# Four layer norms with a provisional centre subtracted under the product, and the remaining mean added afterwards by VectorE

**Profile.** One profiled execution on the slowest core, in us unless ns is written; L12 is line 12 of the kernel. 1 busy time (PEld: TensorE's weight loads), 2 busy tenths in 40 slices (PEclk: granted clock), 3 DMA queues, 4 the chain that ended last, 5 costly groups with the idle time before them and its releaser, 6 DMA issues.

```text
span 3209.7 us, 35331 instructions
## 1 busy us (share of the span) xinstructions
PE 3158.5 (98%) x14125; PEld 2526.7 (79%) x14125; DVE 1529.8 (48%) x2243; ACT 1113.5 (35%) x1711; POOL 94.8 (3%) x73
## 2 busy tenths in 40 slices
PE   8989999999999999999999999999999999999998
PEld 6748888886688888877888878887877888778886
DVE  5575766265557742554424343323554424443322
ACT  3354443223544432334323242222344323243222
POOL 1001000000010000000000100001000000100000
PEclk9999999999999999999999999999999999999999
DMA  5302232342022233312232323322412233223331
GB/s 186 113 10 89 92 105 89 102 133 91 12 94 92 94 103 112 112 50 75 79 99 86 104 70 97 98 94 97 118 53 66 86 98 92 92 76 95 99 95 56
DMA packets 86339, 289.33 MB, mean 90 GB/s; under 512 B 11304, under 2 KB 11320, under 8 KB 85920
## 3 DMA queue, kind: packets, MB, share of 16 engines
q1 hardware_dynamic: 83584, 278.96, 27.8%
q0 software_dynamic: 1440, 6.00, 0.5%
q10 hardware_dynamic: 1152, 2.10, 0.2%
HBM read 272.33 MB, written 2.10 MB: 86 GB/s over the span
## 4 chain that ended last, share of the span: by engine, by line
PE 94%; DVE 2%; ACT 2%; issue 1%; POOL 0%; DMA 0%; ACTq 0%; POOLq 0%; DVEq 0%
PE banks L357 77%; PE banks L384 8%; PE banks L629 2%; PE banks L400 1%; PE banks L406 1%; PE banks L608 1%; PE banks L451 1%; PE banks L475 1%; PE banks L420 1%; PE banks L463 1%; PE banks L655 0%; PE banks L681 0%; ACT prob_e L768 0%; DVE prob_e L1188 0%; DMA x_resid<-x_fm 0%
## 5 line engine op out<-in xcount | busy, mean ns | idle before, releaser
L1103 DVE TENSOR_TENSOR w_lo<-w_raw,w_hi 128x1024 fp32r<-128x1024 f32 (+1 forms) x512 | 621.1, 1223 | 991.5 <-ACT w_hi L720 989.9
L720 ACT ACTIVATE w_hi<-w_raw 128x1024 fp32r<-128x1024 f32 (+1 forms) x512 | 527.2, 1041 | 917.9 <-PE banks L357 840.0
L357 PE MATMUL banks<-h_hi,w_hi 128*128 128x512 f32 x2432 | 754.4, 391 | 10.6 <-DVE h_lo L1131 10.6
L357 PE MATMUL banks<-h_lo,w_hi 128*128 128x512 f32 x2432 | 751.1, 390 | 0.0
L357 PE MATMUL banks<-h_hi,w_lo 128*128 128x512 f32 x2432 | 750.4, 390 | 0.0
L357 PEld LDWEIGHTS banks<-h_hi,w_hi 128*128 128x128 f32 x2432 | 456.1, 188 | 106.8 <-issue 13.6
L357 PEld LDWEIGHTS banks<-h_lo,w_hi 128*128 128x128 f32 x2432 | 458.1, 188 | 95.9
L357 PEld LDWEIGHTS banks<-h_hi,w_lo 128*128 128x128 f32 x2432 | 457.8, 188 | 95.5
L357 PE MATMUL banks<-hid_hi,w_lo 128*128 128x512 f32 x704 | 216.8, 389 | 0.0
L357 PE MATMUL banks<-hid_lo,w_hi 128*128 128x512 f32 x704 | 216.7, 389 | 0.0
L357 PE MATMUL banks<-hid_hi,w_hi 128*128 128x512 f32 x704 | 216.7, 389 | 0.0
(11 more groups left out here) (247 smaller groups left out, 3002.4 us busy)
## 6 DMA issues: line engine op xcount, KB each, us to landing
w_raw<-weights SPq DMA_DIRECT2D x496, 512.0 KB, 3.5
scratch<-scratch SPq DMA_DIRECT2D x128, 64.0 KB, 2.0
w_raw<-weights SPq DMA_DIRECT2D x16, 256.0 KB, 2.6
scratch<-scratch SPq DMA_DIRECT2D x32, 128.0 KB, 2.3
x_resid<-x_fm ACTq DMA_DIRECT2D x8, 256.0 KB, 10.1
decay<-tables POOLq DMA_DIRECT2D x2, 1024.0 KB, 6.2
y_fm<-x_resid SPq DMA_DIRECT2D x8, 256.0 KB, 2.2
rope<-tables POOLq DMA_DIRECT2D x2, 512.0 KB, 4.3
```

What stands on the lines that cost most here:

```text
L357: mm = e.matmul(bank[b][:, :], wt[:, k, j * P:(j + 1) * P], a[:, kt, :], start=kt == 0 and step == 0, stop=kt == k_tiles - 1 and step == 2)
L720: e.activation(m.w_hi[u % HL][:, 0:n], m.raw[u % RAW][:, 0:n], ACT.Copy).then_inc(*mark("w_hi", u))
L1103: e.tensor_tensor(m.w_lo[u % HL][:, 0:n], m.raw[u % RAW][:, 0:n], f32(m.w_hi[u % HL][:, 0:n]), ALU.subtract).then_inc(*mark("w_lo", u))
```

**Old kernel.**

| | before |
|---|---|
| median of 3 runs (lowest to highest) | 3207.04 us (3206.68 to 3213.76) |
| profiled execution, its own time | 3211.49 us |
| its span in the trace | 3209.7 us |
| PE busy | 3158.5 us, 98% of the span |
| DVE / ACT / POOL busy | 1529.8 / 1113.5 / 94.8 us |
| share of the chain that ended last: PE | 94%, of it L357 (the products) 77% |
| filler matmuls of L400 (`keep_clock`) | 165 |

**Task.**

```python
def _layer_norm(x, g, b):
    xf = x.astype(jnp.float32)
    mu = xf.mean(-1, keepdims=True)
    var = jnp.square(xf - mu).mean(-1, keepdims=True)
    return ((xf - mu) * lax.rsqrt(var + NORM_EPS_2) * g.astype(jnp.float32) + b.astype(jnp.float32)).astype(x.dtype)
...
def second_block(x, w_in, ...):
    for l in range(DEPTH):
        proj = x @ w_in[l]
        ...
        mix = (gate_a * y_ret + gate_b * y_ml) @ w_out[l]
        x = _layer_norm(DEEPNORM_ALPHA * x + mix, ln1_g[l], ln1_b[l])

        gu = x @ w_gate_up[l]
        hidden = jax.nn.silu(gu[..., :D_FF_2]) * gu[..., D_FF_2:]
        x = _layer_norm(DEEPNORM_ALPHA * x + hidden @ w_down[l], ln2_g[l], ln2_b[l])
    return x
```

**Change tried.** (1) Under the product before the norm, GpSimd sums tiles 0 to 3 of x; after the first unit of the third panel TensorE makes one matmul of that sum with ones, ScalarE writes it times -2/1024 as a provisional centre, and VectorE adds it to tiles 0 to 3 at once and to tiles 4 to 7 before their products arrive. Squares of these centred tiles are taken as they come. (2) In the last unit of the product, tile 6 gets all its matmuls before tile 7. (3) Behind the product, both the sum and the sum of squares are taken as columns per token; variance is mean of squares less squared mean; the remaining mean is spread to a bank and added by VectorE to each of the 8 tiles (`recentred`), two ahead of the first scaling, the rest between the scalings. Each scaling now writes to x in place, and the shifted x is written after h_lo. The table of the root function is loaded earlier, under the product. The fillers of a layer norm go from 10 + 8 + 9 + 12 to 1 + 2 + 6, those at the RMS norm from 9 and 12 to 3 and 6.

```diff
+                if split_end and panel == tiles // 2 - 1 and kt + nk == k_tiles:
+                    for j, b in enumerate(banks):
+                        for k in range(nk):
+                            for step, (wt, a) in enumerate(((wh, hi), (wh, lo), (wl, hi))):
+                                mm = e.matmul(bank[b][:, :], wt[:, k, j * P:(j + 1) * P], a[:, kt + k, :],
+                                              start=False, stop=k == nk - 1 and step == 2)
+                        mm.then_inc(*mark("gemm", ("tile", st, f0 + j), *[("unit", u)] * j))
+                    break
...
+                if in_third and panel == 2:
+                    in_third()
+                    in_third = None
...
+    def token_sums(b, tile, first, last):
+        for tb in range(TB):
+            mm = e.matmul(bank[b][:, tb:tb + 1], tile[:, tb * P:(tb + 1) * P], m.ones[:, 0:1],
+                          start=first and tb == 0, stop=last, skip_group_check=True)
+        return mm
...
-        gemm_fm("dn" + tag, DT, FT, m.hid_hi[int(tag)], m.hid_lo[int(tag)], ("hid_hi", "hid_lo", tag), lambda f: ("x_new", ("dn" + tag, f)))
+        gemm_fm("dn" + tag, DT, FT, m.hid_hi[int(tag)], m.hid_lo[int(tag)], ("hid_hi", "hid_lo", tag), lambda f: ("x_new", ("dn" + tag, f)),
+                in_third=None if conv else lambda: centre("r" + str(int(tag) - 1), "dn" + tag), split_end=tag != "0")
+
+    def centre(st, gemm):
+        w.wait_ge(*after("tally", (gemm, 3)))
+        bank_is_free(SUM)
+        e.matmul(bank[SUM][:, :], m.ones[:, :], m.tally[:, :], start=True, stop=True).then_inc(*mark("x_sum", st))
+        freed[SUM] = ("centre", st)

...
     flush_squares("r0")
-    keep_clock(9)
+    keep_clock(3)
     spread_inverse("r0")
     freed[SPREAD] = ("x_normed", ("r0", DT - 1))
-    keep_clock(12)
-
-    def layer_norm(st, last, clock_after):
-        w.wait_ge(*after("tally", (last, ON_POOL - 1)))
+    keep_clock(6)
+
+    def layer_norm(st, gemm, clock_after):
+        w.wait_ge(*after("sq_pool", (st, 5)))
+        bank_is_free(SUMSQ)
+        token_sums(SUMSQ, m.scr[0], True, False)
+        w.wait_ge(*after("tally", (gemm, 6)))
+        bank_is_free(SPREAD)
+        token_sums(SPREAD, m.tally, True, False)
+        w.wait_ge(*after("centred_sq", (st, 6)))
+        token_sums(SUMSQ, m.scr[1], False, False)
+        w.wait_ge(*after("x_new", (gemm, 7)))
+        token_sums(SPREAD, m.x[:, 7, :], False, True).then_inc(*mark("sumsq", (st, "sum")))
+        keep_clock(1)
+        w.wait_ge(*after("centred_sq", (st, 7)))
+        token_sums(SUMSQ, m.scr[2], False, True).then_inc(*mark("sumsq", (st, "squares")))
+        freed[SUMSQ] = ("var", st)
+        freed[SPREAD] = ("mean_sq", st)
+        w.wait_ge(*after("mean", st))
         bank_is_free(SUM)
-        e.matmul(bank[SUM][:, :], m.ones[:, :], m.tally[:, :], start=True, stop=False)
-        for f in (6, 7):
-            w.wait_ge(*after("x_new", (last, f)))
-            mm = e.matmul(bank[SUM][:, :], m.ones[:, :], m.x[:, f, :], start=False, stop=f == 7)
-        mm.then_inc(*mark("x_sum", st))
-        keep_clock(10)
-        squares = m.scr + [m.r_bc, m.tally]
-        for n, (f, flow) in enumerate(((3, "centred_sq"), (0, "sq_pool"), (4, "sq_dve"), (6, "sq_dve"))):
-            keep_clock(2)
-            w.wait_ge(*after(flow, (st, f)))
-            sum_square(squares[f], n == 0, n == 3, (st, f))
-        freed[SUM] = ("centred", (st, DT - 1))
-        freed[SUMSQ] = ("root", st)
-        keep_clock(9)
+        spread_columns(SUM, 212).then_inc(*mark("mean_row", st))
+        freed[SUM] = ("recentred", (st, DT - 1))
+        keep_clock(2)
         spread_inverse(st)
         freed[SPREAD] = ("x_normed", (st, DT - 1))
         if clock_after:
-            keep_clock(12)
+            keep_clock(6)

...
-        gemm_fm("wo" + L, DT, DT, m.mix_hi[layer], m.mix_lo[layer], ("mix_hi", "mix_lo", L), lambda f: ("x_new", ("wo" + L, f)))
+        gemm_fm("wo" + L, DT, DT, m.mix_hi[layer], m.mix_lo[layer], ("mix_hi", "mix_lo", L), lambda f: ("x_new", ("wo" + L, f)),
+                in_third=lambda: centre("u" + L, "wo" + L), split_end=True)
...
+    def load_root_table():
+        e.activation(stats[:, 248:249], m.ones[:, 0:1], ACT.Sqrt)
+
     def residual(gemm, st, k_tiles, gain, beside=None):
         for tiles in walk.fm(DT, k_tiles, beside=beside):
+            if not gain and tiles[0][0] == DT - 2:
+                load_root_table()
...
-    def layer_norm(st, gain, shift, split):
-        squares = scr + [m.r_bc, m.tally]
+
+    def layer_norm(st, gemm, k_tiles, shift, split):
+        def centre():
+            load_root_table()
+            w.wait_ge(*after("x_sum", st))
+            e.activation(m.r_bc[:, :], bank[SUM][:, :], ACT.Copy, scale=-2.0 / D).then_inc(*mark("centre", st))
+
+        def centred_square(f, s):
+            e.activation(scr[s][:, :], m.x[:, f, :], ACT.Square).then_inc(*mark("centred_sq", (st, f)))
+
+        for tiles in walk.fm(DT, k_tiles, in_third=centre):
+            if tiles[0][0] == 4:
+                for f in range(4):
+                    w.wait_ge(*after("centred", (st, f)))
+                    centred_square(f, f)
+        for f in (4, 5):
+            w.wait_ge(*after("x_new", (gemm, f)))
+            centred_square(f, f)
+        for f in (6, 7):
+            w.wait_ge(*after("x_new", (gemm, f)))
+            w.wait_ge(*after("sq_pool", (st, f - 5)))
+            centred_square(f, f - 5)
+        w.wait_ge(*after("sumsq", (st, "sum")))
+        e.activation(stats[:, 212:216], bank[SPREAD][:, 0:TB], ACT.Copy, scale=-1.0 / D).then_inc(*mark("mean", st))
+        e.activation(stats[:, 216:220], bank[SPREAD][:, 0:TB], ACT.Square, scale=1.0 / D).then_inc(*mark("mean_sq", st))
+        w.wait_ge(*after("var", st))
+        e.activation(stats[:, 208:212], stats[:, 220:224], ACT.Sqrt, bias=m.eps[:, 1:2]).then_inc(*mark("root", st))
+        if split:
+            for f in range(DT):
+                w.wait_ge(*after("x_normed", (st, f)))
+                e.activation(m.h_hi[:, f, :], m.x[:, f, :], ACT.Identity, bias=m.p(shift, f)).then_inc(*mark("h_hi", (st, f)))
         for f in range(DT):
-            w.wait_ge(*after("centred", (st, f)))
-            e.activation(squares[f][:, :], m.x[:, f, :], ACT.Square).then_inc(*mark("centred_sq", (st, f)))
-        root(st, 1, (st, 6))
-        for f in range(DT):
-            w.wait_ge(*after("x_normed", (st, f)))
-            if split:
-                e.activation(m.h_hi[:, f, :], scr[f % 4][:, :], ACT.Identity,
-                             bias=m.p(shift, f)).then_inc(*mark("h_hi", (st, f)))
-            e.activation(m.x[:, f, :], scr[f % 4][:, :], ACT.Identity, bias=m.p(shift, f)).then_inc(*mark("x_shifted", (st, f)))
+            w.wait_ge(*after("h_lo" if split else "x_normed", (st, f)))
+            e.activation(m.x[:, f, :], m.x[:, f, :], ACT.Identity, bias=m.p(shift, f)).then_inc(*mark("x_shifted", (st, f)))

...
+    def centred_residual(gemm, st, k_tiles):
+        def centre():
+            w.wait_ge(*after("centre", st))
+            for f in range(4):
+                w.wait_ge(*after("x_new", (gemm, f)))
+                e.tensor_tensor(m.x[:, f, :], m.x[:, f, :], m.r_bc[:, :], ALU.add).then_inc(*mark("centred", (st, f)))
+            for f in range(4, DT):
+                e.scalar_tensor_tensor(m.x[:, f, :], m.x[:, f, :], ALPHA, m.r_bc[:, :],
+                                       ALU.mult, ALU.add).then_inc(*mark("prepared", (st, f)))
+
+        for tiles in walk.fm(DT, k_tiles, in_third=centre):
+            for f, b in tiles:
+                w.wait_ge(*after("gemm", ("tile", gemm, f)))
+                if f < 4:
+                    e.scalar_tensor_tensor(m.x[:, f, :], m.x[:, f, :], ALPHA, bank[b][:, :],
+                                           ALU.mult, ALU.add).then_inc(*mark("x_new", (gemm, f)))
+                else:
+                    w.wait_ge(*after("prepared", (st, f)))
+                    e.tensor_tensor(m.x[:, f, :], m.x[:, f, :], bank[b][:, :], ALU.add).then_inc(*mark("x_new", (gemm, f)))

...
-    def layer_norm(st, last, gain, shift, split):
-        squares = scr + [m.r_bc, m.tally]
-        w.wait_ge(*after("x_sum", st))
-        for f in range(DT):
-            w.wait_ge(*after("x_new", (last, f)))
-            e.scalar_tensor_tensor(m.x[:, f, :], bank[SUM][:, :], -1.0 / D, m.x[:, f, :],
-                                   ALU.mult, ALU.add).then_inc(*mark("centred", (st, f)))
-        for f in (4, 6):
-            w.wait_ge(*after("centred_sq", (st, f + 1)))
-            e.tensor_tensor(squares[f][:, :], squares[f][:, :], squares[f + 1][:, :], ALU.add).then_inc(*mark("sq_dve", (st, f)))
+    def layer_norm(st, gain, shift, split):
+        def recentre(f):
+            e.tensor_tensor(m.x[:, f, :], m.x[:, f, :], bank[SUM][:, :], ALU.add).then_inc(*mark("recentred", (st, f)))
+
+        w.wait_ge(*after("sumsq", (st, "squares")))
+        w.wait_ge(*after("mean_sq", st))
```

(104 more changed lines are left out.)

**After the run.** Run time stayed within half a per cent, down by 0.18%.

The changed kernel took 3203.88 us (median of 19 runs, 3200.36 to 3207.72) against 3209.72 us for the kernel before (19 runs, 3203.44 to 3215.94): a ratio of 0.9982, 95% interval 0.9976 to 0.9988. That is 5.8 us less, where 15.5 us less was forecast.

The account below looks back on a forecast made before the run. TensorE was taken to bound the kernel where the change acts. A net 3.2 us per layer norm, 12.8 us for four, plus about 2.7 us at the RMS norm gave 15.5 us less: 3191.5 us, range 3181 to 3200 us.

Parts of the forecast that it names:

- the way from the last product matmul to the end of the spread of the inverse root: In each layer norm, TensorE's path from product to spread end: estimated 9 us in place of 17.3, 8.3 us less.
- TensorE bounds the stretch: Between two large products TensorE passes 19.8 us that hold only the norm's serial chain.
- the fillers stood between a ready reciprocal and the spread: In the layer norm, reciprocal ready at 1859.0 us, spread starting only at 1862.1 because nine fillers stand before it.
- at the RMS norm: Fillers hold the RMS norm's spread 3.1 us beyond the reciprocal; about 2.7 us of that goes.
- what is given back: Costs against the 8.3 us saved per norm: 4.1 us on VectorE and 1.0 us of TensorE, leaving 3.2 us.
- VectorE's recentring: After the spread, VectorE adds the rest of the mean to six tiles, 0.68 us each: 4.1 us in all.
- the provisional sum: Under the product before the norm, it takes 1.0 us of TensorE.
- 9 us from product to spread: Per layer norm: 7.4 us of column sums and spreads, plus three fillers and hops between engines, in place of 17.3.
- five column sums and two spreads: TensorE's work on the way to the spread, at 1.05 to 1.07 us each: 7.4 us.
- The forecast for the four norms: Net gain of 3.2 us per layer norm after what is given back, 12.8 us for four.
- the lower clock in the gap: Few fillers lower the clock into the next product; norms lose about 5 us each: 3212 us; slower by over 0.3%: 0.04.

**Why the prediction was wrong.**

The main cause: the forecast took the way from the last product matmul to the end of the spread of the inverse root as 8.3 us shorter in each of the four layer norms; it became only 5.3 to 6.0 us shorter. So 5.8 us came of the 15.5 us that were forecast. What the new order saves on that way it gives back behind the spread and under the products, so the gain that remains, 6 us, is less than the cut of the fillers brings alone. Four kernels show it:

| | old order | new order |
|---|---|---|
| old fillers round the spreads | 3209.6 us | 3212.0 us, mean 3209.9 us (ratio 1.0002, 0.9992 to 1.0012) |
| fillers cut | 3194.0 us (ratio 0.9950, 0.9938 to 0.9963) | 3203.3 and 3203.9 us (ratios 0.9977, 0.9968 to 0.9986, and 0.9982, 0.9976 to 0.9988) |

The ratios are to the kernel before, each measured beside it. Cutting the fillers alone took 16.7 us off (3210.6 to 3194.0 us); adding the new order to that made the kernel some 9 us slower again.

- Right: that TensorE bounds the stretch, that the fillers stood between a ready reciprocal and the spread (3.1 us in the first norm), and that this goes. With only the fillers cut the spread began 0.16 us behind the reciprocal, and the way from the product's end to the spread's end fell from 17.3 to 14.5 us.
- About right in size, in part by luck: at the RMS norm the forecast was that fillers hold the spread 3.1 us beyond the reciprocal and 2.7 us of it go. The row named for it is of a layer norm, but the trace of the kernel before has these 3.1 us at the RMS norm too, and the stretch between the norm's two products went from 12.0 to 8.6 us, and to 8.9 us in a second trace. But with the new order and the old fillers it took 8.2 us in its trace, where the clock stayed at its upper level. What the fillers cost there depends on the level that they run at (1.89 us for eight, or 4.00 us for nine), and the forecast did not say so.
- Right in kind, a little too high: what is given back. The forecast had 4.1 us of VectorE's recentring and 1.0 us of the provisional sum per norm, 20.4 us in four. Measured: products about 0.9 us longer for each provisional sum; each next product 1.0 us later behind the spread and 2.2 us longer, with a step every 1.92 us as long as VectorE has three operations of 0.68, 0.74 and 0.75 us per tile; 3.3 us in the last norm. That is 4 x 0.9 + 3 x 3.2 + 3.3 = 16.5 us. With VectorE's eight additions of the remaining mean left out the kernel took 3192.6 us, 11 us less.
- Wrong, the step that failed: 9 us from product to spread, 8.3 us less per norm. The forecast's sum took five column sums and two spreads at 1.05 to 1.07 us, all at the upper clock level, and hops for the rest. Measured were 11.0, 14.6, 11.1 and 10.0 us, and 11.4, 15.3, 12.7 and 10.0 us in a second trace: on average 11.7 and 12.3 us against 17.7 us before, so 6.0 and 5.3 us less. Two things lie in the difference. TensorE waits for GpSimd's sum of squares, 0.85 us at the first and third norm and 2.3 us at the second. At the second this is since ScalarE squares tiles 4 and 5 only behind the last weight split of the product: with these squares taken sooner the 2.3 us went, 0.9 us of waiting for GpSimd's sum of x came in their place, and the 0.85 us at the first norm stayed; the kernel took 3201.4 us, not told from the changed one. And the granted clock falls to 1.2 GHz in the middle of the chain: the spreads take 1.5 to 2.1 us, and at the second norm four of the five column sums take 1.65 to 1.84 us. With ten fillers in the second norm's wait its way fell from 14.6 to 11.4 us and the kernel took 3197.2 us. The kernel before has such a slow stretch too (6.8 us at a granted clock of 0.50 in the first norm), but there it lay mostly on fillers.
- The forecast for the four norms was thus 33.2 less 20.4, 12.8 us; the traces give 24.0 less 16.5, 7.5 us, and 21.3 less 16.5, 4.8 us. The difference of two sums nearly as large as each other carried the error of the first.
- The strongest way to the other side that the prediction named, the lower clock in the gap, was real but smaller: it lengthened the chain to the spread and cost the products nothing. In the first trace the products behind the first norm started at the upper level (0.62 us for two matmuls behind the first pair). In a second trace they started at the lower one (1.05 us), yet the products up to the second norm took 362.5 us in both, since VectorE set the pace with 1.92 us per tile.
- Not settled to the last few us: the step from the traces to the medians. From the end of the product at 734 us on, the two traces of the changed kernel are 11.0 and 7.7 us shorter than the trace of the kernel before. Ahead of that point, where the change acts on nothing, they are 2.6 and 2.4 us longer: the granted clock was 0.50 and 0.52 for 6.8 us from 287.9 us on, where the kernel before had 0.53 for 3.6 us. The whole spans differ by 8.4 and 5.4 us, the medians by 5.8 and 6.2 us. The kernel before has one trace, and its runs beside the changed kernel spread over 12.5 us (3203.4 to 3215.9), so that one trace cannot settle 2 to 3 us.

**What to carry to other kernels.**

When a change bundles a cut of fillers with a new order of the work, cost the two apart: here the fillers held a ready result for 3.1 us per norm, and their cut alone gained 16.7 us while the bundle gained 6. Work that is moved off the way to a result but lands between that result and its first use, in the queue that paces the next stage, is paid again once per tile until it is through. And where a trace shows a stretch at the lower clock, ask which instructions it will lie on after the change: here it had lain on fillers, and then lay on the column sums and spreads of the shorter chain, with a wait before them or without, so that the durations read at the upper level were too low a price.

**What the runs showed of the hardware.**

- The run-to-run spread goes with the mean granted clock. Of 11 runs of the kernel with the new order and the old fillers, four took 3204.9 to 3205.7 us at a clock of 0.990 and four 3212.4 to 3213.5 us at 0.987; the other three were 3208.1 us at 0.989, 3212.0 at 0.988 and 3215.5 at 0.986.
- Fewer fillers need not mean a lower clock: the kernel with only the fillers cut had a mean clock of 0.989 to 0.991, the kernel before beside it 0.986 to 0.990.
- Behind a 2.3 us wait at the second norm the clock fell to 1.2 GHz and stayed there for some 10 us of back-to-back column sums, fillers and spreads (granted clock 0.51). Ten fillers in the wait kept it up through all five column sums. But at the fourth norm, with no wait before the column sums, it fell too: the fifth column sum took 1.71 us and the spread behind it 2.06 us.
- The fall comes at different places from run to run. In two traces of one file the first column sum at the second norm took 1.05 us in one and 1.48 us in the other. The Trainium skill, "TensorE: Matmul & The Clock Gate", Part 1, says that the same kernel measures 6, 11 or 14 slow matmuls at its start from run to run; these traces show the same kind of scatter in the middle of a program.
